# Decoder block on eight cores: other places for tile transposes, squares, drains, loads and one gate function in the first stage and at the attention stage's end

## What was changed

The orders of the three engines are other words in `own_order`: TensorE takes t16 after g13; ScalarE takes e12 before g02, the squares s16 to s19 between the last drains and gates instead of behind them; VectorE takes e7, e9, e13 one place or two earlier and the scales s16 to s18 before the last GLU products. SyncE asks for tiles 4 and 5 without a wait, and for the taps at tile 16. GpSimd asks for the third and fourth GLU weights behind `power(13)` and `power(16)`. The first gate's function goes from the third-last group to behind the last one.

```diff
         text = {
-            "PE": "t0 t1 t2 t3 g00 t4 t5 g10 t6 t7 g01 t8 t9 a11 t10 t11 b11 g02 t12 t13 a12 t14 t15 b12 g03 t16 g13 g0h g1h",
-            "ACT": "s0 s1 s2 e0 s3 e2 s4 s5 g00 e4 s6 s7 g10 e6 s8 s9 s10 s11 g01 e8 e10 s12 s13 g11 s14 s15 g02 e12 "
-                   "e14 g12 s16 g03 e16 g13 g0h g1h s17 s18 s19",
-            "DVE": "s0 s1 s2 e1 s3 e3 o s4 s5 g00 e5 s6 s7 g10 e7 s8 s9 s10 s11 g01 e9 e11 s12 s13 g11 s14 s15 g02 e13 "
-                   "e15 g12 s16 g03 g13 g0h g1h s17 s18",
+            "PE": "t0 t1 t2 t3 g00 t4 t5 g10 t6 t7 g01 t8 t9 a11 t10 t11 b11 g02 t12 t13 a12 t14 t15 b12 g03 g13 t16 g0h g1h",
+            "ACT": "s0 s1 s2 e0 s3 e2 s4 s5 g00 e4 s6 s7 g10 e6 s8 s9 s10 s11 g01 e8 e10 s12 s13 g11 s14 s15 e12 g02 s16 "
+                   "e14 g12 s17 g03 s18 g13 e16 s19 g0h g1h",
+            "DVE": "s0 s1 s2 e1 s3 e3 o s4 s5 g00 e5 s6 s7 e7 g10 s8 s9 s10 e9 s11 g01 e11 s12 s13 g11 s14 e13 s15 g02 e15 "
+                   "s16 g12 g03 s17 g13 s18 g0h g1h",
         }[engine]
...
-        e.wait_ge(*tk.at("sq", 1))
-        for n in range(4, 6):
+        for n in range(4, 22):
             self.pA_load(e, n)
-        for n in range(6, 22):
-            self.pA_load(e, n)
-            if n == 11:
+            if n == 16:
                 taps(0)
                 taps(1)
...
-            if n in (0, 1, 7, 15):
-                load_wg((0, 1, 7, 15).index(n))
+            if n in (0, 1, 13, 16):
+                load_wg((0, 1, 13, 16).index(n))
...
-            if G == NG - 3:
-                self.first_gate(e, 0)
             for hp, k in NORM_AT.get(G, ()):
                 self.norm_reciprocal(e, hp, k)
             for u, k in work[3:]:
                 self.p2_evac_scalar(e, u, k)
+        self.first_gate(e, 0)
         self.first_gate(e, 1)
```

## The computation

```python
h = rms_norm(x, g_pre_mix)
z = h @ w_in
q, k, v, glu_in, z_ga, z_gc = split(z)
y_attn = dilated_attention_mixer(q, k, v, rel_bias_table, w_attn_out)
y_conv = conformer_conv_mixer(glu_in, ...)   # u * sigmoid(gate), causal depthwise conv, LN, silu, matmul
merged = sigmoid(z_ga) * y_attn + sigmoid(z_gc) * y_conv
x = x + rms_norm(merged @ w_mix_out, g_post_mix)
h = rms_norm(x, g_pre_ffn)
x = x + rms_norm(swiglu_ffn(h, w_ffn_in, w_ffn_out), g_post_ffn)
```

## Where the time went without the edit

| what | value |
|---|---|
| time, three runs | 1342.9, 1382.22 and 1528.97 us, median 1382.22 us |
| the profiled execution's own time | 1341.41 us |
| its span, slowest core (all cores) | 1339.6 us (1336.1 to 1339.6 us) |
| busy: TensorE / VectorE / ScalarE / GpSimd | 1302.3 / 672.5 / 537.4 / 367.1 us |
| TensorE's share of the chain that ended last | 91% |
| granted TensorE clock, mean of each core | 0.996 to 0.997 |

### Its profile

One profiled execution on the slowest core, in us unless ns is written; L12 is line 12 of the kernel. 1 busy time (PEld: TensorE's weight loads), 2 busy tenths in 40 slices (PEclk: granted clock), 3 DMA queues, 4 the chain that ended last, 5 costly groups with the idle time before them and its releaser, 6 DMA issues.

```text
span 1339.5 us, 24908 instructions; the slowest of 8 cores (1336.1 to 1339.6 us)
## 1 busy us (share of the span) xinstructions
PE 1302.3 (97%) x9116; PEld 716.5 (53%) x9116; DVE 672.5 (50%) x774; ACT 537.4 (40%) x870; POOL 367.1 (27%) x427
## 2 busy tenths in 40 slices
PE   5799999999999999999999999999999999999997
PEld 2355556776776776766444444444444444444443
DVE  5689992465665665667644447832212432221222
ACT  4555433466676676677411124621112322111111
POOL 2468851073263274150000004511101110000000
PEclk9999999999999999999999999999999999999999
DMA  9666842333244243467351206259743114444111
GB/s 244 177 168 165 182 134 67 48 86 68 45 111 84 45 100 72 82 133 197 85 85 16 32 1 179 105 95 157 126 79 63 63 48 79 76 71 75 31 48 63
DMA packets 65416, 126.86 MB, mean 95 GB/s; under 512 B 5633, under 2 KB 40465, under 8 KB 65170
## 3 DMA queue, kind: packets, MB, share of 16 engines
q0 software_dynamic: 21344, 51.91, 24.8%
q1 hardware_dynamic: 42514, 68.13, 16.0%
q10 hardware_dynamic: 1440, 5.24, 1.3%
HBM read 154.54 MB, written 22.63 MB: 132 GB/s over the span
## 4 chain that ended last, share of the span: by engine, by line
PE 91%; DMA 3%; DVE 2%; issue 2%; ACT 1%; POOL 1%; DVEq 0%; ACTq 0%; SPq 0%; POOLq 0%
PE ps L320 69%; PE ps L1791 11%; PE ps L1462 4%; PE ps L1163 3%; PE ps L1138 2%; DMA hT_halo<-w_gate 2%; DMA xin<-x_own 1%; PE ps L1780 1%; DVE xsp L791 1%; PE ps L576 1%; PE ps L1673 1%; POOL stat L500 0%; ACT junkp L682 0%; DVE wcv L775 0%; DVE uT L810 0%
## 5 line engine op out<-in xcount | busy, mean ns | idle before, releaser
L320 PE MATMUL ps<-h2T,wf 128*128 128x512 bf16 x1408 | 304.2, 379 | 0.0
L320 PEld LDWEIGHTS ps<-h2T,wf 128*128 128x128 bf16 x1408 | 137.8, 98 | 166.1
L1844 DVE TENSOR_TENSOR aT<-sgf,ps 128x512 bf16<-128x512 f32 x88 | 60.5, 687 | 237.2 <-PE ps L320 237.2
L320 PE MATMUL ps<-hT_own,wq 128*128 128x512 bf16 x768 | 175.4, 379 | 0.1
L1808 ACT ACTIVATE sgf<-ps 128x512 f32<-128x512 f32 x88 | 52.5, 597 | 245.0 <-PE ps L320 245.0
L1791 PE MATMUL ps<-wf,aT 128*128 128x512 bf16 x660 | 144.1, 379 | 0.0
L1360 DVE SCALAR_TENSOR_TENSOR tmp<-ps,bias 128x1024 f32<-128x1024 f32 x96 | 113.0, 1218 | 53.2 <-PE ps L1138 52.6
L320 PE MATMUL ps<-hT_own,wglu 128*128 128x512 bf16 (+1 forms) x640 | 122.5, 346 | 4.3 <-DVE hT_own L799 2.3
L320 PE MATMUL ps<-hT_own,hT_halo 128*128 128x512 bf16 x512 | 116.4, 379 | 1.8 <-ACT bias L1214 0.9
L320 PEld LDWEIGHTS ps<-hT_own,wq 128*128 128x128 bf16 x768 | 71.8, 98 | 81.5 <-issue 3.0
L320 PE MATMUL ps<-wq,hT_own 128*128 128x128 bf16 x1536 | 105.5, 221 | 0.0
(11 more groups left out here) (161 smaller groups left out, 1771.1 us busy)
## 6 DMA issues: line engine op xcount, KB each, us to landing
wf<-w_f POOLq DMA_DIRECT2D x55, 512.0 KB, 6.4
wq<-w_qkv POOLq DMA_DIRECT2D x12, 768.0 KB, 9.4
xin<-x_own SPq DMA_DIRECT2D x16, 512.0 KB, 8.5
x<-x_own SPq DMA_DIRECT2D x16, 512.0 KB, 17.9
y<-x SPq DMA_DIRECT2D x15, 512.0 KB, 2.6
bias<-bias SPq DMA_DIRECT2D x12, 512.0 KB, 6.0
xin<-x_halo ACTq DMA_DIRECT2D x10, 512.0 KB, 6.0
u_d<-uT SPq DMA_DIRECT2D x8, 520.0 KB, 4.7
```

The source lines that it names most:

```text
L320: ins = e.matmul(out, l, r, start=(start and i == 0), stop=(stop and i == len(pairs) - 1))
L1844: e.tensor_tensor(out=self.aT[:, j, qq * 512:(qq + 1) * 512], in0=self.sgf[n % 2][:, :], in1=self.bank[self.p6_pair(n) + 1][:, :], op=ALU. ...
```

## Expected

TensorE was taken to bound the kernel nearly everywhere (1302.3 of 1339.6 us busy). Terms -3 - 1 - 1.5 + 0.4, about -5 us, took the profiled 1341.41 us to 1336.5 us; range 1328 to 1384 us.

## Timing with the edit

About level: a run takes 0.49% more time than it did.

The change made the kernel slightly slower: 1350.42 us (median of 6 runs, lowest 1349.77) against 1345.01 us (median of 6, lowest 1342.08), a ratio of 1.0049 with a 95% interval of 1.0033 to 1.0066. That is some 6.6 us (0.0049 x 1345), within 2%, and on the other side than forecast.

What follows compares the result with a forecast made beforehand.

Steps and rivals of the forecast that it cites:

- With g13 first this wait is filled, about -3 us.: First 80 us, TensorE's order: g13, its operands there, fills the 3.20 us TensorE stood before t16; about -3 us.
- The first product gains nothing: Start of kernel: tiles 4 and 5 asked some 4 us earlier gain the first product nothing, what follows perhaps 1 us.
- The rival that was named: First GLU weights pushed back 4 us, third asked some 15 us later: g00, then block 2 wait; 1346 us, no own chance.
- The gate: Attention stage's end: 0.71 + 0.63 us of ScalarE behind the last group, where 1.02 us were idle; up to 0.4 us later.

Runs made afterwards that it cites:

- fourth weights at 15: The changed kernel with GpSimd's request for the fourth GLU weights behind power(15) again instead of power(16), all else as changed; 0.9998 of before (0.9988 to 1.0008).

## Afterwards

### Why the prediction was wrong

It forecast 1336.5 us, 5 us less than the profiled 1341.41 us of the kernel before. The changed kernel took 1350.42 us: the change cost 0.49% (0.33 to 0.66%), some 6.6 us.

**The main cause.** The change moved GpSimd's request for the fourth GLU weights from behind `power(15)` to behind `power(16)`, so that it stands directly ahead of GpSimd's four products for the convolution weights of block 0. With the request there, VectorE's scale of tile 16, which meets these products, is held until all four are done: 9.86 us, where it took 3.24 us before and takes 1.28 us alone. With this one number put back and the rest of the change kept, the scale took 2.49 us and the kernel 0.9998 of before (0.9988 to 1.0008). With this one number alone changed in the kernel before, the scale took 10.82 us and the kernel 1.0068 (1.0053 to 1.0083).

**The way to the end.** The new order of VectorE has this scale ahead of the GLU product g12. TensorE's g13 writes over the PSUM bank that this product reads, so it waited 6.8 us. It then ran its 16 matmuls in 6.42 us, where 16 at the full granted clock take 3.62 us: behind the idle stretch the granted clock was 0.50, the lower of its two levels, 1.2 and 2.4 GHz. The kernel before paid a part of both already, 3.20 us of waiting for tile 16 and about 5.3 us for g13, also at 0.50 for some 3 us (estimate: from 65.44 us to 0.15 us before its sigmoid at 70.90 us, as the sigmoid starts 0.15 us behind g13 in the changed kernel). In the changed kernel a wait of 2.47 us for the drain of tile 16 follows. With the scale put back behind g12 the first convolution product came at 86.4 us in place of 93.2 us, though the scale was still held for 6.85 us.

**The failed step: "With g13 first this wait is filled, about -3 us."** The step took the lateness of tile 16's scale for the loads' and the order's, and g13 for ready. But the scale lay beside GpSimd's products in the profile of before, 3.24 us against 1.28 us for its neighbours. It was the slowest scale of the whole first 80 us, and it wasn't asked why. Held for 9.86 us ahead of g12's product, it kept g13 itself waiting for 6.8 us. The prediction priced the requests of GpSimd by their traffic alone, and not by what they stand next to on their own engine.

The step also put nothing on what comes behind g13. Once tile 16's transpose stands behind g13, no product is left to cover its drain, and TensorE waits for it: 2.3 to 2.5 us on every core of the five kernels with the new orders, and on no core of the three with the old ones. So even with the scale let in early the 3.20 us were not saved but became 2.47 us. What the new order gained beyond these 0.7 us was that g13 ran without a gap ahead of it: with the new orders and the old requests, g13 was one of 40 matmuls in a row of 8.80 us, at a granted clock of 1.00, so about 3.5 us instead of 5.3 (estimate, slowest cores).

**What held.** The new orders and the moved gate with the old requests were worth something: the stage ended 4.2 us earlier and the kernel took 0.9989 (0.998 to 0.9999), about 1.5 us less. Waits further on took the rest: on the slowest core VectorE waited 3.75 us for taps and TensorE 3.21 us behind it. No run has TensorE's order alone, so the -3 us have no measurement of their own. "The first product gains nothing" from asking for tiles 4 and 5 at once was right too: ScalarE squared tile 4 at 17.35 instead of 19.89 us, and the first GLU product started at 20.35 instead of 20.48 us.

**The rival that was named.** It had tiles 4 and 5 push back the first weights, and the third ones come too late for block 2, 1346 us in all. Its direction was right; its mechanism did not occur. Up to tile 15 the changed kernel was not behind: TensorE began the 24 matmuls ahead of the wait at 55.39 us, and the kernel before its own at 56.46 us. TensorE shows no wait for GLU weights.

**The gate.** The prediction put up to 0.4 us on the gate function behind the last group of the attention stage. Two waits of TensorE changed there. A wait of 0.9 to 1.1 us for ScalarE stands on every core of the three kernels with the function in its old place and on none of the five with it moved. The wait for the gates' weights went the other way, from 1.1 to 2.3 us on the slowest core of before and changed; it was 0 to 1.1 us on the cores of the three, and 0 to 2.5 us on those of the five. No kernel moved the gate alone, so what the term is worth is open.

**What contends.** The scale of tile 16 reads `xin` and `gbc`, both in SBUF, and was held. The GLU product reads PSUM and one SBUF tile and was not: in the kernel before it took 1.13 us at 64.67 us, in the middle of the same four products, as it does elsewhere. With the scale put back behind g12 it took 1.15 us beside products that held the scale right behind it. The Trainium skill, page "SBUF — State Buffer", section "Who interferes with whom", states that rule: a VectorE instruction with two SBUF inputs contends with a GpSimd instruction that reads SBUF, one with a single SBUF input (outside the modes that use both ports) does not. The traces agree, with 3.24 and 9.86 us for the one and 1.13 us for the other. The same section says that whoever issues first holds the shared ports for its whole instruction. The measurements differ from this and decide: the scale waited through four GpSimd instructions and not one, and in two kernels its record starts 0.43 us before the first of them.

### What to carry to other kernels

When an instruction takes two or eight times as long as its neighbours of the same shape, ask what the other engines run beside it before pricing anything that stands behind it: for a VectorE operation with two SBUF inputs, look at GpSimd. Treat a DMA request of GpSimd as part of its compute order too, and look at what follows it directly. When an instruction is moved to fill a wait, look also at what its old neighbours covered: here the moved transpose's drain came to stand open for 2.47 us. A stage that ends 4 us earlier can run into waits of the next one; here about 1.5 of 4.2 us reached the metric, which counts the slowest core.

### What the runs showed of the hardware that was not expected

The end of the scale follows a rule in all kernels in which it meets the products. Each GpSimd product takes 2.35 us, but for one of 3.33 us where the scale slips in. These lines give shortest, median and longest time in ns and the first and last start, first in the kernel before, then in the changed one:

```profile
L775 POOL TENSOR_TENSOR wcv<-wtap,mask x4: 2349/2352/3331, 61.3 to 69.2; 128x1280 bf16<-128x1280 f32 x4
```

```profile
L772 POOL TENSOR_TENSOR wcv<-wtap,mask x4: 2346/2358/2375, 55.7 to 62.7; 128x1280 bf16<-128x1280 f32 x4
```

In the kernel before the long one is the second: it stood for about 1 us while the scale ran, so there the two engines took turns. Where GpSimd's last instruction ahead of the products was a computation, the scale ended about 1.1 us behind the first product (before: 61.31 + 2.35 + 1.08 = 64.74 us; fourth weights at 15: 55.48 + 2.35 + 1.08 = 58.91 us), and the four products took 10.3 us. Where it was a DMA request, the scale, on every core, ended about 1.1 us behind the fourth (changed: 55.72 + 9.31 + 1.10 = 66.13 us; before with the fourth weights at 16: 62.11 + 9.30 + 1.09 = 72.50 us), and the four took 9.3 us. Who starts first does not decide it: the scale started 0.19, 0.94 and 1.16 us behind the first product in kernels where it slipped in, and 0.55 and 3.56 us behind it, or 0.43 us ahead of it, in kernels where it did not. In the one kernel where GpSimd waited for the scale between its request and its products, nothing collided, and it tells nothing of this.

That the neighbourhood of the request decides is shown by moving it alone, both ways. Why it does is open: how GpSimd's products keep the scale out behind a request is not shown, and a different number of products, or another instruction between the request and the products, was not tried.
